# A gate and the queries as block products, and ten instead of eight expert groups gathered on chip

**Trace summary.** One profiled execution on the slowest core, in us unless ns is written; L12 is line 12 of the kernel. 1 busy time (PEld: TensorE's weight loads), 2 busy tenths in 40 slices (PEclk: granted clock), 3 DMA queues, 4 the chain that ended last, 5 costly groups with the idle time before them and its releaser, 6 DMA issues.

```text
span 937.0 us, 13929 instructions
## 1 busy us (share of the span) xinstructions
PE 897.1 (96%) x5263; PEld 516.7 (55%) x5263; DVE 453.4 (48%) x821; ACT 194.1 (21%) x337; POOL 90.1 (10%) x194
## 2 busy tenths in 40 slices
PE   5899999999999999999999999999998999899996
PEld 2455569879995687444444453545453545354532
DVE  4229969846788346444334433242333233323267
ACT  3150611313210013122121111121112121111111
POOL 3000000000000000312121111111111111111100
PEclk9999999999999999999999999999999999999999
DMA  9999354644568847899999999999999999999996
GB/s 345 356 400 358 118 199 135 210 148 135 195 218 307 325 192 275 327 412 420 420 419 420 420 420 421 420 421 420 420 420 422 420 421 420 421 421 422 415 417 244
DMA packets 84463, 321.35 MB, mean 343 GB/s; under 512 B 9690, under 2 KB 38542, under 8 KB 55465
## 3 DMA queue, kind: packets, MB, share of 16 engines
q1 hardware_dynamic: 70368, 289.43, 77.7%
q0 software_dynamic: 8640, 21.47, 5.9%
q10 hardware_dynamic: 5384, 9.51, 2.8%
HBM read 296.79 MB, written 33.59 MB: 353 GB/s over the span
## 4 chain that ended last, share of the span: by engine, by line
PE 86%; DMA 6%; DVE 3%; issue 2%; SPq 1%; ACT 1%; DVEq 0%; POOLq 0%; ACTq 0%
PE bank L685 25%; PE bank L714 13%; PE bank L2094 13%; PE bank L2199 7%; PE bank L671 5%; PE bank L2321 4%; PE bank L2306 4%; DMA arena<-expert_rows 3%; DMA arena<-in_w_mod_dram 2%; PE bank L2186 2%; PE bank L2349 2%; PE bank L665 2%; PE bank L638 2%; DVE arena L526 1%; PE bank L703 1%
## 5 line engine op out<-in xcount | busy, mean ns | idle before, releaser
L685 PE MATMUL bank<-arena 128*32 128x512 f32 (+2 forms) x1568 | 251.2, 598 | 6.7 <-issue 6.7
L685 PEld LDWEIGHTS bank<-arena 128*32 128x32 f32 (+2 forms) x1568 | 88.4, 122 | 164.2 <-issue 164.2
L714 PE MATMUL bank<-arena 128*32 128x512 f32 (+2 forms) x784 | 127.8, 595 | 4.4 <-issue 4.0
L2094 PE MATMUL bank<-arena 128*128 128x384 f32 x384 | 126.5, 487 | 2.4 <-ACT arena L1842 2.4
L2094 PEld LDWEIGHTS bank<-arena 128*128 128x128 f32 x384 | 71.9, 190 | 51.8 <-issue 4.4
L714 PEld LDWEIGHTS bank<-arena 128*32 128x32 f32 (+2 forms) x784 | 42.1, 121 | 67.1 <-issue 65.2
L719 DVE SCALAR_TENSOR_TENSOR arena<-bank,arena 128x512 f32<-128x512 f32 x35 | 26.3, 751 | 102.8 <-PE bank L714 102.6
L2199 PE MATMUL bank<-arena 128*128 128x192 f32 x448 | 74.0, 326 | 0.0
L2199 PEld LDWEIGHTS bank<-arena 128*128 128x128 f32 x448 | 72.8, 190 | 0.5 <-issue 0.2
L727 ACT ACTIVATE arena<-arena 128x1024 f32<-128x1024 f32 x35 | 40.2, 1148 | 157.8 <-DVE arena L723 154.1
L526 DVE SCALAR_TENSOR_TENSOR arena<-arena 128x2048 f32<-128x2048 f32 x28 | 64.6, 2348 | 3.2 <-DMA arena<-in_w_mod_dram 2.8
(11 more groups left out here) (270 smaller groups left out, 865.3 us busy)
## 6 DMA issues: line engine op xcount, KB each, us to landing
arena<-in_w_up_e_dram SPq DMA_DIRECT2D x64, 1024.0 KB, 29.2
arena<-in_w_down_e_dram SPq DMA_DIRECT2D x64, 1024.0 KB, 29.0
arena<-in_w_gate_e_dram SPq DMA_DIRECT2D x64, 1024.0 KB, 26.8
arena<-in_w_mod_dram SPq DMA_DIRECT2D x24, 1024.0 KB, 7.3
arena<-in_w_in_dram SPq DMA_DIRECT2D x22, 1024.0 KB, 8.0
expert_rows<-arena SPq DMA_DIRECT2D x6, 2048.0 KB, 22.2
arena<-expert_rows SPq DMA_DIRECT2D x12, 1024.0 KB, 23.2
arena<-in_w_out_dram SPq DMA_DIRECT2D x4, 1024.0 KB, 9.8
```

The lines of the kernel that those rows point to most:

```text
L685: ins = pe.matmul(bank[off:off + width, :], x_T[:, k, off:off + width], w[:, :, k, :], start=(k == 0), stop=(k == KT - 1))
L714: ins = pe.matmul(banks[5 + i][off:off + width, :], actT_e[:, P * k + off:P * k + off + width], w[:, k, 512 * i:512 * i + 512], start=(k = ...
L2094: ins = pe.matmul(ps[:, 0:TOK], w[:, k, P * (n % 2):P * (n % 2) + P], hT[:, k, :], start=(k == 0), stop=(k == KT - 1))
```

**Starting point.**

- time, median of 3: 939.05 us (938.69 to 939.22)
- profiled execution: time; span: 938.73 us; 937.0 us
- TensorE busy: 897.1 us (96%)
- VectorE, ScalarE, GpSimd busy: 453.4, 194.1, 90.1 us
- chain that ended last: PE 86%, DMA 6%, DVE 3%, issue 2%
- HBM traffic over the span: 353 GB/s
- granted TensorE clock: 0.994

**Computes.**

```python
mod = (jax.nn.silu(cond) @ w_mod + b_mod)[:, None, :]
h = rmsnorm(x, norm1_w) * (1 + sc1) + sh1
(u_in, gate_b, gate_c, q, k, v, g_out, lr_f, lr_b,
 gate_br_conv, gate_br_gla) = jnp.split(h @ w_in, points, axis=-1)
y_conv = gate_b * conv3_rows(gate_c * u_in, conv_w, conv_b, rows, row_len)
y_gla, s_f, s_b = gla_mixer(q, k, v, g_out, lr_f, lr_b, w_decay, b_decay, gla_norm_w, s0_f, s0_b)
merged = (jax.nn.sigmoid(gate_br_conv) * (y_conv @ w_br_conv)
          + jax.nn.sigmoid(gate_br_gla) * (y_gla @ w_br_gla))
x = x + g1 * (merged @ w_out)
h2 = rmsnorm(x, norm2_w) * (1 + sc2) + sh2
x = x + g2 * moe(h2, ...)   # w_gate_e, w_up_e: 64 x 1024 x 256, w_down_e: 64 x 256 x 1024
...
```

**Modification.**

`gb` and `q` join the pairs that are computed in block products, four pairs more; `k` moves between them, and the first half of the first value tile stands before the last products of `q`. The sums of features are formed earlier, the sums of weights for the new pairs lie in other space, and modulation units arrive and are added in another order. The first attention scores stand ahead of the last two products of the output gate, and the sum of the modulation rows moves behind half a projection of the first branch gate. `ON_CHIP` lists ten groups instead of eight. The diff, cut to its core:

```diff
 
 QUADS = plan_quads()
 NQ = len(QUADS)
-ON_CHIP = [12, 15, 18, 21, 24, 27, 30, 33]
...
 NARROW = NE - FIXED - (MIDDLE - BIG)
 ADDED = NQ - 2
...
 
-    places = [("k", 0), ("k", 1), ("q", 0), ("q", 1), ("v", 1), ("go", 1), ("go", 1), ("go", 1),
+    places = [("k", 0), ("k", 1), ("q", 1), ("q", 1), ("v", 1), ("go", 1), ("go", 1), ("go", 1),
...
 
-PAIRS = [("go", 0), ("go", 1), ("gbc", 2), ("gbc", 3)] + [("gbg", i) for i in range(4)]
-GO_PAIRS = 2
+PAIRS = [(name, i) for name in ("gb", "q", "go") for i in range(2)] + [("gbc", 2), ("gbc", 3)]
...
 
-    last = [] if g in (0, GO_PAIRS) else [g - 1]
-    return ([("p1", g)] + [("oT", h) for h in range(NH) if g == GO_PAIRS + 1] + [("p5", g)] + [("p3", n) for n in last]
+    last = [] if g in (GB, Q, GO, GATES) else [g - 1]
+    return ([("p1", g)] + [("oT", h) for h in range(NH) if g == GATES + 1] + [("p5", g)] + [("p3", n) for n in last]
             + [("p6", g)] + [("p4", n) for n in last] + [("p2", g), ("p7", g)])
 
 
 def output_gate_jobs():
     jobs = []
     for d in range(2):
-        jobs += block_products(d) + [("kt", d, h) for h in range(NH)]
-    return jobs + [("p3", 1), ("p4", 1)]
+        jobs += block_products(GO + d) + [("kt", d, h) for h in range(NH)]
+    return jobs + [("sc", d, 0) for d in range(2)] + [("p3", GO + 1), ("p4", GO + 1)]
...
+
+def projection_jobs():
+    jobs = [("gc", c) for c in range(CT)] + block_products(GB) + block_products(GB + 1)
+    jobs += [("k", 0), ("p3", GB + 1), ("p4", GB + 1)] + [("k", c) for c in range(1, CT)]
+    jobs += block_products(Q) + block_products(Q + 1)
+    return jobs + [("v", 0), ("p3", Q + 1), ("p4", Q + 1), ("v", 1), ("v", 2)]
 
 
...
-        for name in ("p1", "p6", "p7", "p4"):
-            block_bank[name, g] = 4 + 2 * (g % 2)
-        for name in ("p5", "p3"):
-            block_bank[name, g] = 5 + 2 * (g % 2)
-        block_bank["p2", g] = 3
+        first, second, third = {GB: (1, 2, 3), Q: (5, 0, 1)}.get(g, (4 + 2 * (g % 2), 5 + 2 * (g % 2), 1 if g == Q + 1 else 3))
+        block_bank.update({(name, g): first for name in ("p1", "p6", "p7", "p4")})
+        block_bank.update({(name, g): second for name in ("p5", "p3")})
+        block_bank["p2", g] = third
...
-        weight_sums = [at(a_mix + 1536 * i, 3, 4, P) for i in range(2)]
+
+        def weight_sums(g, n):
+            early = (a_rms, a_gla)[g % 2]
+            return at(early if g < GO else a_mix + 1536 * (g % 2), 3, 4, P)[:, n]
...
-        gate_rows_of = {"go": y_gla, "gbc": g_conv, "gbg": g_gla}
+        block_scale = {"q": float(P) ** -0.5}
+        gate_rows_of = {"gb": gb_sb, "q": qT, "go": y_gla, "gbc": g_conv, "gbg": g_gla}
...
+            def sum_weights(g):
+                unit_arrived(dve, PAIRS[g])
+                if g >= 2:
+                    full(dve, ("p3", g - 2))
+                s1, s2, s4 = (weight_sums(g, n) for n in range(3))
+                block_sum(s1, weight_block(g, 1, 0), weight_block(g, 1, 1), ALU.add)
+                block_sum(s2, s1, weight_block(g, 0, 0))
+                block_sum(weight_block(g, 1, 0), weight_block(g, 0, 0), weight_block(g, 1, 0))
+                block_sum(s4, weight_block(g, 0, 1), s2)
+
+            def add_block(product, copied, g, i, j):
+                drained(dve, (copied, g))
+                full(dve, (product, g))
+                block = gate_block(g, i, j)
+                src = bank((product, g))[:, 0:HALF]
+                if PAIRS[g][0] in block_scale:
+                    ins = dve.scalar_tensor_tensor(out=block, in0=src, scalar=block_scale[PAIRS[g][0]], in1=block,
+                                                   op0=ALU.mult, op1=ALU.add)
+                else:
+                    ins = dve.tensor_tensor(block, block, src, ALU.add)
+                free(ins, (product, g))
+
+            def rows_complete(name, n):
+                for product in ("p2", "p3", "p4", "p5"):
+                    drained(dve, (product, pair_of(name, n)))
+
+            dve.wait_ge(S["features_ready"], 3)
+            for k in (0, 1, 2, 3, 6, 7):
+                drained(dve, ("xT", k))
+            t1, t2, t3, t4 = (feature_sums[:, n] for n in range(4))
+            block_sum(t1, feature_block(0, 1), feature_block(0, 0))
+            block_sum(t2, feature_block(1, 1), t1)
+            block_sum(t3, feature_block(1, 1), feature_block(0, 1))
+            block_sum(t4, feature_block(1, 0), t2)
             for name, dst in (("lrp", lr_part), ("lr", lrT)):
                 job = (name,)
...
@@ -1270,6 +1299,32 @@
                                         u_sb[:, n, CTX:TOK].rearrange("p (r t) -> p r t", t=GRID), ALU.mult)
                 free(ins, job)
                 drained(dve, job)
+
+            sum_weights(GB)
+            conv_input(0)
+            sum_weights(GB + 1)
+            conv_input(1)
+            zf = zz.rearrange("p a b c -> p (a b c)")
+            cf = cum.rearrange("p a b c -> p (a b c)")
...
             for d in range(2):
                 b = chunks(cum, d)
...
+                if d == 0:
+                    add_block("p3", "p6", GB, 0, 1)
+                    add_block("p2", "p1", GB + 1, 0, 0)
+                    add_block("p5", "p7", GB + 1, 1, 1)
+                else:
+                    add_block("p3", "p6", GB + 1, 0, 1)
...
-                drained(dve, ("gb", n))
+                rows_complete("gb", n)
...
+            def factor(d, n):
+                f = (tail_f, key_f, qry_f, cum)[n]
+                dve.wait_ge(S["exp_ready"], 4 * d + n + 2)
+                if n < 2:
+                    drained(dve, ("k", NH - 1))
+                else:
+                    rows_complete("q", 0)
+                    rows_complete("q", 2)
+                dve.tensor_tensor(f[:, d], f[:, d], kT if n < 2 else qT, ALU.mult).then_inc(S["fac_ready"], 1)
+
+            sum_weights(Q)
+            add_modulation(dve, 1, 0, link)
+            factor(0, 0)
+            factor(0, 1)
+            add_block("p2", "p1", Q, 0, 0)
+            sum_weights(Q + 1)
+            add_block("p5", "p7", Q, 1, 1)
+            add_modulation(dve, 1, 1, link)
+            add_block("p3", "p6", Q, 0, 1)
+            add_block("p2", "p1", Q + 1, 0, 0)
+            add_block("p5", "p7", Q + 1, 1, 1)
+            add_modulation(dve, 1, 2, link)
+            add_block("p3", "p6", Q + 1, 0, 1)
+            for d, n in ((0, 2), (0, 3), (1, 0), (1, 1), (1, 2), (1, 3)):
+                factor(d, n)
+            dve.wait_ge(S["fac_ready"], 8)
+            sum_weights(GO)
+            add_modulation(dve, 1, 3, link)
             add_modulation(dve, 1, 4, link)
-            sum_weights(1)
-            add_block("p2", "p1", 0, 0, 0)
-            add_block("p5", "p7", 0, 1, 1)
+            sum_weights(GO + 1)
+            add_block("p2", "p1", GO, 0, 0)
+            add_block("p5", "p7", GO, 1, 1)
             add_modulation(dve, 1, 5, link)
...
+                if h == 0:
+                    mod_bias(1)
                 if h == 1:
...
             dve.sem_inc(S["state_done"], 1)
-            sum_weights(GO_PAIRS + 1)
+            sum_weights(GATES + 1)
...
-            def key_tails(d):
-                for h in range(NH):
-                    full(act, ("kt", d, h))
-                    free(act.activation(k_tail[:, d, h, :], bank(("kt", d, h))[:, 0:TOK], ACT.Copy), ("kt", d, h))
-
             def copy_block(product, g, i, j):
...
                 name, u = PAIRS[g]
@@ -1918,18 +1950,51 @@
                 block = gate_block(g, 1, 1)
                 act.activation(block, block, function)
 
-            copy_block("p1", 0, 0, 0)
-            copy_block("p6", 0, 0, 1)
-            copy_block("p7", 0, 1, 1)
+            def copy_pairs(g):
+                copy_block("p1", g, 0, 0)
+                copy_block("p6", g, 0, 1)
+                copy_block("p7", g, 1, 1)
+                copy_block("p1", g + 1, 0, 0)
+                copy_block("p6", g + 1, 0, 1)
+                copy_block("p4", g, 1, 0)
+                copy_block("p7", g + 1, 1, 1)
+
+            copy_pairs(GB)
+            for d in range(2):
+                act.wait_ge(S["last_ready"], d + 1)
+                act.activation(a_last[:, d, :], a_last[:, d, :], ACT.Exp, scale=1.0 / GATE_NORM)
+                for f in (tail_f, key_f, qry_f, cum):
+                    act.activation(f[:, d], f[:, d], ACT.Exp, scale=1.0 / GATE_NORM).then_inc(S["exp_ready"], 1)
+                if d == 0:
+                    copy_block("p4", GB + 1, 1, 0)
+
+            act.wait_ge(S["conv_done"], 1)
+            for n in range(CT):
+                full(act, ("k", n))
+                free(act.activation(kT[:, n, :], bank(("k", n))[:, 0:TOK], ACT.Copy), ("k", n))
+            copy_pairs(Q)
+            copy_block("p4", Q + 1, 1, 0)
...
-            for name in ("gc", "gb", "k", "q"):
-                project(name, CT)
-
-            for t in range(NT):
-                job = ("v", t)
-                ps = start(job)
-                for i in range(2):
```

(190 more changed lines are left out.)

**Outcome.** Run time stayed within half a per cent, up by 0.23%.

The changed kernel takes 941.69 us (median of 16, 938.12 to 945.47) against 939.11 us for the kernel before beside it: a ratio of 1.0023 on record, 95% interval 1.0013 to 1.0033 (the two medians alone give 1.0027). It is slower by about 0.2%. The profiled execution took 942.73 us, 1.0 us over the median; its span is 941.0 us.

The account below looks back on a forecast made before the run. TensorE was taken to bound up to about 400 us, then full DMA engines in the expert loop, with TensorE close behind; 3.8 + 0.7 = 4.5 us of gain, 939.05 to 934.5 us, between 930.5 and 939.5.

Parts of the forecast that it names:

- I take 1 us of stalls: First part, before the expert loop: VectorE's sums and additions for four pairs mostly fit its idle time, costing 1 us.
- The strongest way to be slower: VectorE delays query and output-gate products, no first-part gain; half the on-chip groups' 8.4 us uncovered: 943 us; slower: 0.15.
- The gain of the block products: First part: four pairs take 36.4 to 37.1 us instead of 40.0 for two projections, about 3.3 us gained.
- The wait of 1.5 us before the sum of the modulation rows: First part: moving the sum hides its wait of 1.5 us on ScalarE.
- what happens in the first part reaches the end: The experts' weight traffic starts after TensorE, so about 3.8 us of first-part gain should reach the end.
- the two on-chip groups: Expert loop: two gathers fewer gain 1.8 us where DMA bounds, up to 2 us lost otherwise; 0.7 us gain taken.
- the 8.4 us that the prediction priced as added TensorE work: Expert loop: an on-chip group takes TensorE 17.2 us, a gathered one 13.0, so two more cost 8.4 us.

**Why the prediction was wrong.**

**The main cause.** The change makes VectorE add modulation units later, and the weight ring then frees two places late: the load of the first value weights begins at 130.2 us and that of the second output-gate weights at 162.3 us, each just as the addition that holds its place ends. TensorE waits 3.1 us for the first. The second holds up VectorE's sums of weights, and through them the addition that frees a bank for the key tails, so TensorE waits 3.2 us more. Behind both waits TensorE runs at half clock for a while. With nothing altered but VectorE's order, units 1 and 3 added early, the time fell from 941.69 to 936.94 us (0.9984 of the kernel before, interval 0.9975 to 0.9993); with eight on-chip groups the same reordering took it from 940.98 to 938.49 us. The wait for the value weights and the half clock were gone; of the 3.2 us, 2.3 stayed.

**The step that failed: "I take 1 us of stalls".** The prediction granted VectorE's new sums and additions 1 us of TensorE stalls. The trace has 3.1 + 3.2 + 0.5 = 6.8 us of waits, the last of them ahead of the second pair of queries. On top, the prediction had no term for the clock, which fell to half, 1.2 GHz, behind both long waits (0.57 and 0.50 granted in the windows of 136 to 140 and 172 to 176 us). The first value products took 5.2 us for 16 records where 96 records took 20.7 us before (3.5 us for 16), the next pair 11.7 instead of 9.1 us, and three transposes 0.35 us more: 1.8 + 2.6 + 0.35 = 4.7 us. Waits and clock cost 11.5 us. The strongest way to be slower, in which VectorE's added work holds up the products of the queries and the output gate, was half right. It missed what stands behind the units that VectorE consumes late; but with these units added early, TensorE still waited 1.6 us ahead of the second pair of queries and 2.3 us in the key tails, with VectorE at work nearly without a gap before each.

**The gain of the block products: right in sign, too small.** The prediction put four pairs in place of two projections at about 3.3 us of gain, from a projection of 20.0 us. It took that from the 64 records that lie in or touch a window of 20 us. The records of a projection start 0.3225 us apart, as the start of the first of 60 and that of the next job in the kernel before show ((138.90 - 119.55) / 60):

```profile
119.55 19.51 PE L2094 MATMUL bank<-arena 128*128 128x384 f32 x60
138.90 20.88 PE L2186 MATMUL bank<-arena 128*128 128x256 f32 x96
```

So 64 records take 20.6 us, and two projections less four pairs at 9.1 us save 4.9 us. The wait of 1.5 us before the sum of the modulation rows is gone, as predicted. Then -4.9 - 1.5 + 6.8 + 4.7 = +5.1 us, while the first branch product, the step that follows this stretch, came 6.2 us later (279.6 against 273.4 us). In the run with the early additions -4.9 - 1.5 + 2.3 + 1.6 = -2.5 us, while it came 1.2 us earlier (272.2 us). The 1.1 and 1.3 us that are left lie in small pieces: the stretch begins 0.2 and 0.4 us later, 0.6 and 0.7 us pass at the waits beyond the idle time listed, and the rest is spread over later jobs.

**The share of the clock.** No run took the half clock away and left the waits. The changed kernel with eight on-chip groups, the same up to the expert loop, comes near. Its waits were 3.1 and 3.0 us, but its clock was at half for less time: 0.62 and 0.69 were granted in the windows of 136 to 140 and 172 to 176 us, against 0.57 and 0.50. The pair behind the second wait took 10.3 instead of 11.7 us, and the first branch product came at 277.8 instead of 279.6 us.

**Right: what happens in the first part reaches the end.** The prediction let the experts' weight traffic start with TensorE and carry the first part's gain or loss to the end. DMA traffic runs at 420 GB/s from 420 to 920 us in both kernels. The changed kernel has moved 2.9 MB less by 420 us, 7 us of traffic, and 0.70 MB, 1.7 us, less has to be moved in all. The span of the profiled execution grew by 4.0 us, and the median time by 2.6.

**Right in kind: the two on-chip groups.** The prediction took 0.7 us of gain, between 1.8 us gained and 2 us lost. Measured, ten groups instead of eight were worth 1.55 us in the kernel with early additions (936.94 against 938.49 us), nothing that can be told in the kernel before (0.9993, interval 0.9984 to 1.0002), and nothing in the changed kernel (ratios 1.0023 and 1.0026). Of the 8.4 us that the prediction priced as added TensorE work, 5.8 us went into waits for weights, which shrank from 8.1 to 2.3 us with the early additions.

**Still open.** Why the ten groups pay with the early additions and not visibly in the kernel before wasn't settled; the difference of the two is about 1 us. Nor did a run shorten VectorE's work to take away the 1.6 and 2.3 us that are left with the early additions; that its length sets them is read from the trace.

**What to carry to other kernels.**

Work that an engine does off the critical path may hold a buffer that the critical path needs: before its place in the order is moved, follow the buffer it frees to the next load into it, and that load to its reader. What counts is the time at which the place comes free (here 118.4 against 130.1 us) and the 5.2 us that the 1 MB load then took. Where that engine has hardly a gap left, as VectorE here, a step that TensorE gains may be lost again at the next wait for it. Take the length of a step from the starts of its records, not from the number of records that a window counts. Price a stall of TensorE with the clock behind it, and check whether the stall lies in a stretch that TensorE bounds, where it counts, or in one that the DMA engines bound: in the expert loop here 5.8 us of added work went into waits that were there anyway.

**What the runs showed of the hardware.**

- Behind idle times of 3.1 and 3.2 us TensorE was granted half its clock, 0.57 in the window of 136 to 140 us and 0.50 in that of 172 to 176 us; behind idle times of 1.6 and 2.3 us in the run with early additions it was granted 1.00. The Trainium skill, "TensorE: Matmul & The Clock Gate", section "What's actually happening", describes a gate with two levels, 1.2 and 2.4 GHz, set by how busy the engine has lately been. The trace agrees: while 0.50 was granted, records of 192 columns started 0.32 us apart, against 0.16 us at 1.00.
- The changed kernel's times spread over 7.4 us. The nine of its 16 executions with a mean granted clock of 0.990 to 0.993 took 940.65 to 945.47 us; the seven of 0.996 to 0.998 took 938.12 to 940.35 us, with a median of 939.45, only 0.3 us over the kernel before. That the half-clock stretches of the first part make this difference is argued, not shown: only one of these executions has a trace.
